# The gate's silu from an exponential, an addition, a reciprocal and a product

## The edit

ScalarE evacuates the gate with an exponential of minus the gate, which is in the table that is loaded anyway, and both table loads are gone. VectorE adds one, takes the reciprocal and multiplies by the gate, which it reads from the bank again. Each of its steps waits for the one before, and `evac_dve` counts up at the last; the products with `mix` wait for that counter.

```diff
-        yst, inv2 = small[:, 66:70], small[:, 70:78]
+        yst, inv2, minus_inv = small[:, 66:70], small[:, 70:78], small[:, 78:79]
...
-                    act.preload_act_table_set("silu_and_others")
-                    last = act.activation(sg[:, j % 2, :], ps[:, G_BANK, :], ACT.Silu, scale=inv[:, 2:3])
-                    act.preload_act_table_set("natural_log_exp_and_others")
+                    last = act.activation(sg[:, j % 2, :], ps[:, G_BANK, :], ACT.Exp, scale=minus_inv)
...
+                dve.tensor_scalar(minus_inv, inv[:, 2:3], -1.0, None, ALU.mult)
...
-                    dve.wait_ge(evac_dve, SEC_NO[name])
-                    dve.sem_inc(evac_dve, 1)
+                    dve.wait_ge(evac_act, s)
+                    gate = sg[:, j % 2, :]
+                    dve.tensor_scalar(gate, gate, 1.0, None, ALU.add).then_inc(g_silu, 1)
+                    dve.wait_ge(g_silu, 2 * j + 1)
+                    dve.reciprocal(gate, gate).then_inc(g_silu, 1)
+                    dve.wait_ge(g_silu, 2 * j + 2)
+                    dve.scalar_tensor_tensor(gate, ps[:, G_BANK, :], inv[:, 2:3], gate, ALU.mult, ALU.mult).then_inc(evac_dve, 1)
                     return
...
-                dve.wait_ge(evac_act, SEC_NO[f"g{j}"] + 1)
+                dve.wait_ge(evac_dve, SEC_NO[f"g{j}"] + 1)
```

More of the change, by code:

```diff
@@ L446, in build @@
             "lr_normed", "lr_act", "lr_dve", "mem_diag", "mem_spread", "invm_set", "invk_set", "mk_norm", "mk_hi")
-        g_bfirst = sem("g_bfirst")
+        g_bfirst, g_silu = sem("g_bfirst"), sem("g_silu")
         g_z, g_abs, g_exp, g_ln, g_min, g_la, g_scan, g_bsp, g_decay, g_first, g_kexp, g_qexp = sems(
```

## What the kernel has to compute

```python
proj = h @ w_in[l]
dq, dk, dv, gq, gk, gv, g_lr, mq, gate = jnp.split(proj, IN_SPLIT_IDX, axis=-1)
a = dilated_attention(...)
o_gla = gla_attention(...)
o_mem = memory_attention(...)
mix = jnp.concatenate([a, o_gla, o_mem], axis=-1)      # 2048 columns
y = (mix * jax.nn.silu(gate)) @ w_out[l]
x = x + rmsnorm(y, norm_post_w[l])
```

## The kernel as it stood

| what | value |
|---|---|
| median of 3 runs | 680.13 us (679.43 to 692.8) |
| profiled execution | 681.24 us, its span 679.5 us |
| TensorE busy | 641.9 us, 94% of the span |
| ScalarE busy | 354.8 us, 52% |
| VectorE busy | 275.6 us, 41% |
| GpSimd busy | 390.4 us, 57% |

### Profiler output for the unedited kernel

How to read it: one execution, slowest core, us unless ns; L and a number is a source line. 1 busy time by engine, 2 the same in 40 slices (tenths; PEclk the granted TensorE clock), 3 DMA queues, 4 the chain that set the end, 5 groups by cost and what they waited for, 6 DMA issues and landing times.

```text
span 679.5 us, 10556 instructions; the slowest of 8 cores (670.8 to 679.5 us)
## 1 busy us (share of the span) xinstructions
PE 641.9 (94%) x3874; PEld 570.8 (84%) x3874; DVE 275.6 (41%) x473; ACT 354.8 (52%) x675; POOL 390.4 (57%) x333
## 2 busy tenths in 40 slices
PE   4898999899989999999999999999989999999894
PEld 3687988688878888888899989999979999989672
DVE  3798635435662222222402322411224243342687
ACT  4788646536854444444543645546454343343574
POOL 1443335546746566666555566567775576666473
PEclk9999999999989999999999999999989999999898
DMA  7998347876525555555544445546546443455681
GB/s 216 303 288 274 86 107 158 192 195 169 165 71 166 168 172 173 171 166 174 171 141 145 153 154 170 171 123 197 170 130 178 127 124 101 139 147 191 187 262 62
DMA packets 65350, 113.18 MB, mean 167 GB/s; under 512 B 11687, under 2 KB 17895, under 8 KB 65300
## 3 DMA queue, kind: packets, MB, share of 16 engines
q1 hardware_dynamic: 62608, 106.51, 53.1%
q0 software_dynamic: 2000, 4.79, 2.4%
q10 hardware_dynamic: 692, 1.22, 0.6%
HBM read 111.39 MB, written 6.99 MB: 174 GB/s over the span
## 4 chain that ended last, share of the span: by engine, by line
PE 78%; DVE 6%; ACT 6%; DMA 5%; issue 3%; SPq 1%; POOL 0%; DVEq 0%; ACTq 0%
PE ps L1471 23%; PE ps L1424 5%; PE ps L1425 5%; PE ps L1426 5%; PE ps L1406 4%; PE ps L1382 4%; PE ps L1381 4%; PE ps L1380 4%; PE ps L1410 4%; PE ps L1407 4%; DMA xtb<-in_x_t 3%; ACT w_hi L699 2%; DMA w_raw<-in_w_units 2%; PE ps L1601 1%; PE ps L1592 1%
## 5 line engine op out<-in xcount | busy, mean ns | idle before, releaser
L625 POOL TENSOR_TENSOR w_lo<-w_raw,w_hi 128x512 fp32r<-128x512 f32 x237 | 313.3, 1343 | 210.1 <-ACT w_hi L699 208.5
L699 ACT ACTIVATE w_hi<-w_raw 128x512 fp32r<-128x512 f32 (+1 forms) x314 | 187.3, 623 | 157.3 <-PE ps L1426 49.0
L1471 PE MATMUL ps<-hTa_hi,w_hi 128*128 128x352 f32 (+1 forms) x352 | 94.4, 350 | 1.5 <-DVEq L1072 1.3
L1001 DVE TENSOR_TENSOR w_lo<-w_raw,w_hi 128x512 fp32r<-128x512 f32 x61 | 57.3, 943 | 85.5 <-ACT w_hi L699 85.4
L1471 PE MATMUL ps<-hTa_lo,w_hi 128*128 128x352 f32 (+1 forms) x352 | 89.2, 335 | 0.0
L1424 PE MATMUL ps<-w_hi,hTa_hi 128*128 128x256 f32 x288 | 81.7, 284 | 0.6 <-POOL w_lo L625 0.5
L1471 PE MATMUL ps<-hTa_hi,w_lo 128*128 128x352 f32 (+1 forms) x320 | 81.0, 335 | 0.0
L1425 PE MATMUL ps<-w_lo,hTa_hi 128*128 128x256 f32 x288 | 80.5, 280 | 0.0
L1426 PE MATMUL ps<-w_hi,hTa_lo 128*128 128x256 f32 x288 | 80.4, 279 | 0.0
L1471 PEld LDWEIGHTS ps<-hTa_hi,w_hi 128*128 128x128 f32 x352 | 58.9, 193 | 7.2 <-DVE vhl L1108 1.7
L1471 PEld LDWEIGHTS ps<-hTa_lo,w_hi 128*128 128x128 f32 x352 | 59.4, 192 | 0.0
(11 more groups left out here) (252 smaller groups left out, 1210.4 us busy)
## 6 DMA issues: line engine op xcount, KB each, us to landing
w_raw<-in_w_units SPq DMA_DIRECT2D x274, 256.0 KB, 3.3
w_raw<-in_x_units SPq DMA_DIRECT2D x32, 256.0 KB, 2.8
xta<-in_x_t SPq DMA_DIRECT2D x16, 384.0 KB, 7.2
bias_tables<-bias_rows SPq DMA_DIRECT2D x12, 320.0 KB, 7.0
over_v<-in_w_units SPq DMA_DIRECT2D x14, 256.0 KB, 4.0
w_raw<-in_w_units SPq DMA_DIRECT2D x16, 192.0 KB, 8.2
tab<-bias_tables POOLq DMA_DIRECT2D x12, 256.0 KB, 3.6
xtb<-in_x_t SPq DMA_DIRECT2D x16, 128.0 KB, 9.2
```

The costliest lines, as they stand in the source:

```text
L625: pool.tensor_tensor(low(u), raw(u), r32(w_hi[:, u % PARTS, :]), ALU.subtract).then_inc(lo_pool, 1)
L699: act.activation(dst[:, 0:n], src[:, 0:n], ACT.Copy).then_inc(hi_done, 1)
L1471: mm = pe.matmul(out_, wt, (thi, tlo)[part], start=first and n == 0 and opens, stop=final and n == len(passes) - 1 and closes)
```

## Forecast, written ahead of the run

The prediction took TensorE to bound this stage, a gate costing time only where TensorE waits for its evacuation. Late ends at gates 0 to 3 summed to 6.7 us, all on the path: 687 us, between 682 and 692.

## Measured

New time over old: 1.0276, so slower.

The changed kernel takes 698.06 us (697.3 to 699.74, 4 runs) against 680.51 us before in the same session: the ratio is 1.0276, 95% interval 1.0252 to 1.03. It is 17.5 us slower, and outside the range of 682 to 692 us. The ratio leaves out the run of the kernel before that took 692.8 us, more than 1.5% above the fastest, and so it is not the quotient of these medians.

A forecast was written before the change was run, and what follows sets the result against it.

The forecast's parts named there:

- Waits: TensorE waits longer behind the gates: 2.9 us less about 0.9 at gate 0, then 1.3, 2.0 and 1.4; 6.7 us in all.
- The reciprocal: VectorE's reciprocal on 512 columns in each gate's chain: taken as 3.5 us, from 3.1 or 3.8 us by the one-column row used.
- the addition: VectorE's step before the reciprocal in each gate's chain, on 512 columns: near 0.5 us.
- The terms 3.5, 0.5 and 0.7: VectorE's reciprocal, addition and product at each gate, taken as a 4.8 us chain behind a 0.7 us exponential, 5.5 us in all.
- The wait for a weight part: TensorE's wait at gate 0's bank before the change: about 0.9 us, subtracted from the 2.9 us forecast there.
- the saved loads: Both table loads taken from ScalarE, 2.6 us a gate; with a 0.7 us reciprocal and no late bank they bring 679 us.
- the sum: The added TensorE waits at the four gates: 6.7 us, all counted on the path, giving 687 us.
- No slack: TensorE, after the gate waits, has no slack later to give the 6.7 us back.

## Afterwards

### Why the prediction was wrong: it counted the waits and not the clock behind them

**The main cause.** VectorE's addition, reciprocal and product hold the gate's PSUM bank, and hold up VectorE's own next step, while TensorE has nothing else to do. The waits that follow, and the half clock of TensorE behind them, are the whole loss: 10.0 us of waits and 6.1 us of clock on the slowest core, whose span grew by 16.2 us. From the start of the exponential at gate 0 (386.8 us) to the end of the product (393.4 us) 6.6 us pass. Before, the bank was free with the end of the silu, 2.0 us after the first table load began and 0.6 us before TensorE came back to it; the second load held up only ScalarE. The reciprocal decides the loss: with it left out, and the addition and the product kept, the kernel took 677.75 us, 20 us less than the change. With the chain kept whole but the bank copied out and released by ScalarE it took 684.25 us, 14 us less: the held bank is the larger part, and the attention steps queued behind the chain on VectorE, above all the low part of the split query, are the smaller.

**Waits: the mechanism was right, the sizes too low by a third.** The prediction put the waits at 2.9 us behind gate 0 (2.0 net of one of 0.9 us that goes), 1.3 behind gate 1, 2.0 behind gate 2 and 1.4 us more than before behind gate 3, 6.7 us in all. Measured were 3.82, 1.95 and 2.23 us, and 1.80 us more than before behind gate 3. The reciprocal was well sized, 3.5 us against 3.35, though its source was thin: two rows of 10 columns and one, stretched to 512, with 3.1 to 3.8 us open. The mis-sized term of the chain is the addition, taken as 0.5 us "as the operations on 512 columns have" and measured at 1.06 to 1.52 us, mean 1.30. No group of VectorE's operations on 512 columns has a mean under 0.67 us in the trace before, and the weight subtraction right ahead of gate 0 took 1.37 us there. The terms 3.5, 0.5 and 0.7 also add up to 4.7 us and not to the 4.8 us that the prediction went on with, which matters little. The wait for a weight part that the saved loads should have taken away was over-sized too, 0.5 us on TensorE's own row and not 0.9, and 0.7 us of such a wait came back later. Together TensorE waited 10.0 us more, where 6.7 were forecast: 2.2 us of the difference are the chain's, 1.1 us the weight part's. With waits of 10.0 us alone the time would have been 690.5 us, still in the range.

**The step that failed: the sum had no term for the clock.** It took each microsecond of waiting as one microsecond of time. After the waits behind gates 0, 1 and 3 (3.8, 1.95 and 3.5 us without work) the granted clock was 0.50 during 5.3, about 3.3 and about 6.7 us of work, which costs 7.7 us; before the change one such stretch cost 1.6 us. That is 6.1 us net, of which the forecast had nothing, although the profile before already showed a stretch at clock 0.53 from 501.0 to 504.4 us, which began 1.3 us after a wait of 1.7 us. With 39 throwaway products filling the four waits the clock stayed at 1.00 and the kernel took 688.65 us, 9.4 us less than the change, though TensorE did more. The Trainium skill, TensorE: Matmul & The Clock Gate, Part 1, says that the throttled clock is the default and that activity releases it; by that rule a wait can cost a second time. The traces agree in three of the four places: 0.50 behind the idle waits of gates 0, 1 and 3 and 1.00 behind the filled ones. Behind gate 2 the clock stayed at 1.00 although TensorE had idled for 2.23 us.

**No slack: right.** The prediction said that TensorE gives nothing back. The first operation of each gate's evacuation stood 0.1 us later than before at gate 0 (386.8 against 386.65), 6.0 us at gate 1 (426.4 against 420.35), 9.6 us at gate 2 (469.5 against 459.86), 13.0 us at gate 3 (508.24 against 495.28), and the span ended 16.2 us later. Nothing was recovered.

**What the removed loads gave.** With the exponential alone and nothing on VectorE the kernel took 676.53 us against 681.07 us, 4.5 us faster. So the saved loads were worth something, and the change lost that and 17.5 us more.

**What stays open.** Which of the waits is followed by half clock differs between cores whose waits are the same: the cost is 4.6 to 7.8 us per core, and the metric takes the slowest core, which had the most in the profiled execution. No run shows what decides it. The mean span of the eight cores is steadier: 689.9 us with the change, 682.1 us with the waits filled (7.8 us less, where the half clock is 5.8 us on the mean), and 678.4 us with the bank copied out, its run of 707.47 us left out (11.5 us less, where the rows give about 9.7: 8.2 us of waits gone, 1.65 us of a new one, 3.2 us less at half clock). Both come out about 2 us lower than the rows give, and the kernel without the reciprocal 1.5 us lower. The change was not timed beside these kernels, so a difference between the sessions would fit, but that is not shown.

### What to carry to other kernels

Before moving an elementwise function from one engine to another, ask who waits for its last step: here a PSUM bank was released by it, so the length of the chain counted and not the busy time of the engine that got lighter. If TensorE is to wait, price the wait and also the half-clock stretch that may follow it, by a stretch of the same trace that shows one. And look at all cores: the slowest may be the one where most such stretches fell together. When a slow chain has to read a bank, let a short copy release the bank (0.69 to 0.73 us on ScalarE here, with which the loss fell from 17.5 to about 3 us). What TensorE needs next might also go ahead of the chain in that engine's order; no run here tried it.

### What the hardware showed that was not expected

- A reciprocal on 512 columns on VectorE takes 3.35 us in all four places (3.352 to 3.354), 6.5 ns a column, against 0.75 us for a scaled product of the same size. The Trainium skill, VectorE: DVE Perf Modes, First, the fixed hardware budget, says that the reciprocal is an iterative division with a repeat count of 8. With the 0.96 GHz that the page states, an estimate by one column in 8 cycles would be 4.3 us; the measurement is lower and decides.
- An addition of a constant on 512 columns in SBUF took 1.06 to 1.52 us, while a scaled product that reads PSUM took 0.75 us each time. GpSimd had a weight subtraction running at each of the four. The Trainium skill, SBUF — State Buffer, SBUF: two separate sides, says that VectorE and GpSimd share a pair of ports that one of them locks for a whole instruction; these spans would fit such a wait. The product of `mix` and the gate factor, on 512 columns in SBUF, agrees with it behind gate 0: it took 0.69 us in the kernel before, where GpSimd stood idle, and 1.46 us in the kernel with the bank copied out, where GpSimd was subtracting. For the addition itself no run had GpSimd quiet, so there it isn't shown.
- How long TensorE stands still does not alone tell whether the clock falls: behind a wait of 2.23 us (gate 2) it stayed at 1.00, behind one of 1.95 us (gate 1) it was 0.50 on core 5 and 1.00 on core 6. The fall can come within the wait, as at gate 0, where the clock was 1.00 until 392 us and 0.54 from 392 to 393 us, with TensorE idle until 393.5 us. And it can come after work has begun again: behind gate 3 the clock was still 1.00 through the wait of 3.5 us and 0.50 only from 515 us on.
